# Attention probabilities made twice: scores recomputed with the keys on the partitions, less the maximum, in place of turning the probabilities

**Trace summary.** The page is one execution under the profiler, slowest core; times in us unless marked ns, Lnnn a source line. Parts: engine busy times, 40 slices in busy tenths (PEclk is TensorE's granted clock), DMA queues, the critical chain, the costliest instruction groups (busy, mean ns, idle before and its releaser), DMA issues. The chain is left out here.

```text
span 4826.4 us, 84581 instructions
## 1 busy us (share of the span) xinstructions
PE 4047.1 (84%) x34010; PEld 3165.5 (66%) x34010; DVE 2191.7 (45%) x4945; ACT 994.2 (21%) x1930; POOL 973.7 (20%) x1020
## 2 busy tenths in 40 slices
PE   5999768787769999999569997788868699999993
PEld 3444556665439999999444444566654499999993
DVE  3334165554555444444433332655536544444444
ACT  2233234333110000000123322433331100000001
POOL 0035044442210010000000440444412101000000
PEclk9999888788879999999779998887879799999997
DMA  7465323321538989998564654233224299988994
GB/s 256 161 225 189 90 62 86 75 47 43 183 110 239 269 247 256 261 258 254 159 229 150 232 182 102 62 72 72 56 74 157 99 271 260 261 254 256 263 260 154
DMA packets 822396, 836.63 MB, mean 173 GB/s; under 512 B 91800, under 2 KB 667352, under 8 KB 815868
## 3 DMA queue, kind: packets, MB, share of 16 engines
q1 hardware_dynamic: 740540, 711.23, 49.3%
q10 hardware_dynamic: 69856, 80.89, 5.0%
q0 software_dynamic: 11616, 38.94, 3.5%
HBM read 698.83 MB, written 132.10 MB: 172 GB/s over the span
## 5 line engine op out<-in xcount | busy, mean ns | idle before, releaser
L2341 PE MATMUL ffn_hb<-ffn_xT,ffn_w 128*128 128x144 f32 x8192 | 1092.1, 293 | 64.9 <-issue 52.3
L2341 PEld LDWEIGHTS ffn_hb<-ffn_xT,ffn_w 128*128 128x128 f32 x8192 | 1057.7, 196 | 73.7 <-issue 58.1
L442 PE MATMUL front_acc<-front_w,front_xmT 128*128 128x512 f32 (+2 forms) x2304 | 873.9, 539 | 26.5 <-DVE front_xmT L635 25.4
L442 PEld LDWEIGHTS front_acc<-front_w,front_xmT 128*128 128x128 f32 x2304 | 436.7, 191 | 450.2 <-issue 433.1
L2349 PE MATMUL ffn_acc<-ffn_hT,ffn_w 128*128 128x144 f32 x4096 | 548.8, 287 | 0.0
L2349 PEld LDWEIGHTS ffn_acc<-ffn_hT,ffn_w 128*128 128x128 f32 x4096 | 520.2, 190 | 0.8
L2389 ACT ACTIVATE ffn_en<-ffn_hb 128x144 f32<-128x144 f32 x256 | 74.6, 291 | 1574.0 <-PE ffn_hb L2341 1574.0
L2488 DVE TENSOR_TENSOR ffn_hT<-ffn_en,ffn_hb 128x144 f32<-128x144 f32 x256 | 77.8, 304 | 604.9 <-ACT ffn_en L2389 604.4
L2273 POOL DMA_INDIRECT ffn_xe<-scratch_xhat,ffn_g_idx x34 | 34.6, 1019 | 1469.0 <-DVEq L2443 1469.0
L2062 PE MATMUL mixer_acc<-mixer_wout,mixer_oT 128*128 128x512 f32 x576 | 254.3, 600 | 0.0
L2412 DVE TENSOR_SCALAR_CACHE_REDUCE ffn_junk<-ffn_row,ffn_pair 128x128 f32<-128x128 f32 (+2 forms) x324 | 245.5, 758 | 6.5 <-DVE ffn_yp L2461 5.1
(11 more groups left out here) (316 smaller groups left out, 5290.1 us busy)
## 6 DMA issues: line engine op xcount, KB each, us to landing
ffn_w<-in_w_e SPq DMA_DIRECT2D x768, 512.0 KB, 6.4
x_res<-in_w_mod SPq DMA_DIRECT2D x32, 1024.0 KB, 5.3
x_res<-scratch_proj SPq DMA_DIRECT2D x36, 768.0 KB, 6.5
scratch_proj<-front_out ACTq DMA_DIRECT2D x90, 256.0 KB, 2.1
ffn_row<-scratch_affT SPq DMA_DIRECT2D x36, 576.0 KB, 6.5
front_w<-in_w_mod SPq DMA_DIRECT2D x8, 2048.0 KB, 9.1
front_w<-in_w_in ACTq DMA_DIRECT2D x8, 2048.0 KB, 10.4
scan_qk<-scratch_qkv SPq DMA_DIRECT2D x16, 1024.0 KB, 10.1
```

Of the source, the lines that this page charges most:

```text
L442: mm = pe.matmul(acc[:, U % 2, 0:size], xmT[:, k, t * P:(t + 1) * P], w[:, n % 2, k, 0:size], start=k == 0, stop=k == KD - 1)
L2341: mm = pe.matmul(hb[:, b, i * CAP:(i + 1) * CAP], w[:, r, k, :], xT[:, s, k, :], start=k == 0, stop=k == KD - 1)
```

**Starting point.**

| what | number |
|---|---|
| profiled execution, its own time | 4828.48 us |
| its span in the trace | 4826.4 us |
| TensorE matmul busy | 4047.1 us (84%) |
| TensorE weight loads busy | 3165.5 us (66%) |
| VectorE busy | 2191.7 us (45%) |
| ScalarE busy | 994.2 us (21%) |
| GpSimd busy | 973.7 us (20%) |
| mean granted clock of TensorE | 0.896 of full speed |

**Reference program.**

```python
qa = concat([q_nope, axial_rope(q_rope), q_rope])     # 64 + 32 + 32 = 128
k_lat = concat([k_nope, axial_rope(k_rope), zeros])   # 1024 latent keys
k_ctx = concat([k_nope_c, zeros, kr_c])               # 128 cached keys
ka, va = concat([k_ctx, k_lat]), concat([v_c, v])
s = einsum('bqhd,bkhd->bhqk', qa, ka) * scale
o = einsum('bhqk,bkhd->bqhd', softmax(s), va)
```

**Modification.** The probabilities are no longer turned. Scores with queries on the partitions are still made, but only for their maximum, which VectorE takes straight from the PSUM banks. The maximum of each query is turned into a row by a small product with the identity, and VectorE writes that row under the queries as a 97th component; the keys get -1 there. A second product, with the keys as the stationary side, gives the turned scores less the maximum, and ScalarE's exponential reads them from PSUM and writes the turned probabilities. The sum comes from a column of ones beside the values (65 columns for 64). Queries are kept in two versions (rotated for the latent keys, raw for the cached and context keys), so that the contraction has 96 or 97 rows instead of 128. VectorE also reads the product with the values from PSUM, so each bank of scores is now given free by VectorE (`drained`), each bank of probabilities by ScalarE (`taken`). The column of ones, the layouts and the loads follow; that plain part is cut here.

```diff
                 dve.memset(ka[:], 0.0).then_inc(own, step())
+                dve.wait_ge(own, step.n)
+                dve.memset(ka[:, :, :, QD:QD + 1], -1.0).then_inc(own, step())
...
+                            dve.memset(values[:, :, :, VD:], 1.0).then_inc(own, step())
...
-    def key_parts(n):
-
-        return [(0, P)] if unit(n)[1] == 0 else [(0, 512), (512, 512), (1024, P)]
-
-    turn = {}
+    def key_tiles(n):
+
+        return [[0]] if unit(n)[1] == 0 else [[2, 3, 4, 5], [6, 7, 8, 9], [1]]
+
+    turn, taker = {}, []
+
+    def next_turn(key, engine):
+
+        turn[key] = len(taker)
+        taker.append(engine)
+
     for j in range(TILES + 2):
         for name, t in (("project", j - 1), ("latent", j), ("queries", j - 2)):
             if 0 <= t < TILES:
-                turn[name, t] = len(turn)
+                next_turn((name, t), "act")
     for i in range(2 * UNITS + 2):
-        name, n = ("scores", (i + 1) // 2) if i % 2 or i == 0 else ("prob", i // 2 - 1)
-        for c in range(len(key_parts(n)) if n < UNITS else 1):
-            turn[name, n, c] = len(turn)
-
-    def last_turn(name, n):
-
-        return turn[name, n, len(key_parts(n)) - 1 if n < UNITS else 0]
+        if i == 1:
+            next_turn(("row", 0), "dve")
+        if i % 2 or i == 0:
+            n = (i + 1) // 2
+            for c in range(len(key_tiles(n)) if n < UNITS else 1):
+                next_turn(("scores", n, c), "dve")
+        else:
+            n = i // 2 - 1
+            for c in range(len(key_tiles(n))):
+                if c == len(key_tiles(n)) - 1 and n + 1 < UNITS:
+                    next_turn(("row", n + 1), "dve")
+                next_turn(("prob", n, c), "act")
+
+    def taken_count(i):
+
+        return sum(x == taker[i] for x in taker[0:i + 1]) + 1
...
+                def ring_bank(key):
+                    i = turn[key]
+                    pe.wait_ge(drained if taker[i - 2] == "dve" else taken, taken_count(i - 2))
+                    return ring[:, i % 2, :]
+
                 def weigh_values(b, u):
-                    h, t = unit(u)
-                    pe.wait_ge(taken, last_turn("prob", u) + 2)
-                    j0, nk = (0, 1) if t == 0 else (1, 9)
-                    for k in range(nk):
-                        mm = pe.matmul(b[:, P:P + VD], probT[:, k * P:(k + 1) * P], kv[:, h % 2, KEYS_W + (j0 + k) * VD:KEYS_W + (j0 + k + 1) * VD],
-                                       start=k == 0, stop=k == nk - 1)
+                    h = unit(u)[0]
+                    tiles = sum(key_tiles(u), [])
+                    pe.wait_ge(taken, taken_count(turn["prob", u, len(key_tiles(u)) - 1]))
+                    for k, j in enumerate(tiles):
+                        mm = pe.matmul(b[:, P:P + VD + 1], probT[:, u % 2, k * P:(k + 1) * P], kv[:, h % 2, KEYS_W + j * (VD + 1):KEYS_W + (j + 1) * (VD + 1)],
+                                       start=k == 0, stop=k == len(tiles) - 1)
                     mm.then_inc(made, 1)
 
                 def scores(n):
                     if n >= UNITS:
-                        i = turn["scores", n, 0]
-                        pe.wait_ge(taken, i)
-                        weigh_values(ring[:, i % 2, :], n - 2)
+                        weigh_values(ring_bank(("scores", n, 0)), n - 2)
                         return
                     h, t = unit(n)
                     if t == 0:
                         pe.wait_ge(kv_in[h % 2], 32 * (h // 2) + 33)
                     pe.wait_ge(q_in[n % 4], 16 * (n // 4) + 17)
-                    k0 = 0 if t == 0 else P
-                    parts = key_parts(n)
-                    for c, (at, size) in enumerate(parts):
-                        i = turn["scores", n, c]
-                        pe.wait_ge(taken, i)
-                        mm = pe.matmul(ring[:, i % 2, 0:size], qT[:, n % 4, :], kv[:, h % 2, k0 + at:k0 + at + size], start=True, stop=True)
+                    parts = key_tiles(n)
+                    for c, tiles in enumerate(parts):
+                        b = ring_bank(("scores", n, c))
+                        version = 0 if tiles[0] > 1 else 1
+                        mm = pe.matmul(b[:, 0:len(tiles) * P], qT[0:QD, n % 4, version, :], kv[0:QD, h % 2, tiles[0] * P:(tiles[-1] + 1) * P], start=True, stop=True)
                         if c < len(parts) - 1 or n < 2:
                             mm.then_inc(made, 1)
                         else:
-                            weigh_values(ring[:, i % 2, :], n - 2)
-
-                def turn_prob(u):
-                    pe.wait_ge(exp_a, u + 2)
-                    for c, (at, size) in enumerate(key_parts(u)):
-                        i = turn["prob", u, c]
-                        pe.wait_ge(taken, i)
-                        for k in range(0, size, P):
-                            mm = pe.transpose(ring[:, i % 2, k:k + P], prob[:, u % 2, at + k:at + k + P], ident)
+                            weigh_values(b, n - 2)
+
+                def turn_max(n):
+                    b = ring_bank(("row", n))
+                    pe.wait_ge(max_v, n + 2)
+                    pe.matmul(b[0:QD + 1, 0:P], mx[:, n % 2:n % 2 + 1].to_broadcast([P, QD + 1]), ident, start=True, stop=True).then_inc(made, 1)
+
+                def turned_scores(u):
+                    h = unit(u)[0]
+                    pe.wait_ge(drained, taken_count(turn["row", u]))
+                    parts = key_tiles(u)
+                    for c, tiles in enumerate(parts):
+                        if c == len(parts) - 1 and u + 1 < UNITS:
+                            turn_max(u + 1)
+                        b = ring_bank(("prob", u, c))
+                        version = 0 if tiles[0] > 1 else 1
+                        for k, j in enumerate(tiles):
+                            mm = pe.matmul(b[:, k * P:(k + 1) * P], kv[0:QD + 1, h % 2, j * P:(j + 1) * P], qT[0:QD + 1, u % 4, version, :], start=True, stop=True)
                         mm.then_inc(made, 1)
 
                 def attend(i):
+                    if i == 1:
+                        turn_max(0)
                     if i % 2 or i == 0:
                         scores((i + 1) // 2)
                     else:
-                        turn_prob(i // 2 - 1)
+                        turned_scores(i // 2 - 1)
...
+                        x = qst[:, t % 2].rearrange("p (h c) -> p h c", h=H_MLA)
+                        for version, at, rows in ((0, 0, slice(0, QD)), (1, 0, slice(0, NOPE)), (1, NOPE, slice(QD, P))):
+                            dst = T["qT"][:, version, at:at + rows.stop - rows.start, t * P:(t + 1) * P]
+                            act.dma_start(dst.rearrange("h p c -> p h c"), x[rows]).then_inc(q_out[t % 2], 16)
 
                 def load_query(n):
                     h, t = unit(n)
-                    act.dma_start(qT[:, n % 4, :], T["qT"][h, :, t * P:(t + 1) * P]).then_inc(q_in[n % 4], 16)
-
-                def scores(n):
-                    if n == 0:
-                        act.wait_ge(q_out[0], 16 * 5 + 1)
-                        act.wait_ge(q_out[1], 16 * 4 + 1)
-                        for u in range(3):
-                            load_query(u)
-                    if 1 <= n <= UNITS:
-                        u = n - 1
-                        w = P if unit(u)[1] == 0 else 9 * P
-                        act.wait_ge(max_v, u + 2)
-                        act.activation(prob[:, u % 2, 0:w], prob[:, u % 2, 0:w], ACT.Exp, bias=mx[:, u % 2:u % 2 + 1], scale=MLA_SCALE,
-                                       accum_out=den[:, u % 2:u % 2 + 1]).then_inc(exp_a, 1)
-                    if n < UNITS:
-                        parts = key_parts(n)
-                        for c, (at, size) in enumerate(parts):
-                            i = turn["scores", n, c]
-                            act.wait_ge(made, i + 2)
-                            ins = act.activation(prob[:, n % 2, at:at + size], ring[:, i % 2, 0:size], ACT.Copy)
-                            if c < len(parts) - 1 or n < 2:
-                                ins.then_inc(taken, 1)
-                            else:
-                                act.activation(pv[:, n % 2], ring[:, i % 2, P:P + VD], ACT.Copy).then_inc(taken, 1)
-                        if n + 3 < UNITS:
-                            load_query(n + 3)
-                    else:
-                        i = turn["scores", n, 0]
-                        act.wait_ge(made, i + 2)
-                        act.activation(pv[:, n % 2], ring[:, i % 2, P:P + VD], ACT.Copy).then_inc(taken, 1)
-                    h, t = unit(n)
-                    if t == 2 and h + 1 < H_MLA:
-                        act.dma_start(kv[:, (h + 1) % 2, 0:KEYS_W], T["keys"][h + 1]).then_inc(kv_in[(h + 1) % 2], 16)
-                        act.dma_start(kv[:, (h + 1) % 2, KEYS_W:], T["vals"][h + 1]).then_inc(kv_in[(h + 1) % 2], 16)
-                    if n >= 3:
-                        store_head(n - 3)
```

(136 more changed lines are left out.)

**Forecast.** TensorE was taken to set the scan's pace, busy 45.78 of 60 us. Some 32 us for 64 longer units and 15 us of waits for VectorE led to 4880 us, between 4820 and 4940.

**Outcome.** Slower: a run takes 3.4% more time than it did.

The changed kernel takes 4999.23 us (median of 4 runs, 4998.03 to 5000.75) against 4835.27 us before: a ratio of 1.0345, 95% interval 1.0329 to 1.0362. It is slower by 164 us; 45 us were forecast, and the time lies above the forecast range.

What follows compares the result with a forecast made beforehand.

Steps and rivals of the forecast that it cites:

- The failed step: In the scan, TensorE waits directly for VectorE, also while doing the recurrences' work: 15 us put on that.
- the length of its reductions: On VectorE, per attention unit: one reduction of 1.35 us goes, three of about the same sum and two small steps come.
- The plain unit: One attention unit on TensorE, 6.42 us scores to scores: net 0.5 us longer, some 32 us over 64 units.
- the second products with the row: On TensorE per unit: products about 2.1 us, row 0.25, last part 0.6; about 3.0 against 2.3 for turns, plus 0.7.
- The scores' wait behind a long exponential: In each attention unit, scores no longer wait behind a long exponential on ScalarE, giving back about 0.2 us.
- The way to the other side: In the scan, a shorter maximum-to-probabilities chain removes waits and TensorE's gaps take the longer products: about 4790 us; faster by over 0.2%: chance 0.2.

**Why the prediction was wrong.**

**The main cause: TensorE now waits in place for VectorE, and its clock is low for longer.** Before, ScalarE freed the attention's PSUM banks; it was busy for 238 of 623 us of the scan. After, VectorE frees the banks of the scores and writes the row of the maximum, in between transposes and updates of the recurrences, each engine by a fixed list. With the row and the second products kept, but the banks freed by ScalarE and the row turned from a constant so that nothing of the attention on TensorE waited for VectorE, the kernel took 4891.59 us: a ratio of 1.0119 to before, where the whole change has 1.0345. In the scan that is 53.1 us per layer (711.0 to 657.9), 60% of the loss of 88.3. About 34 of the 53 us are idle time on TensorE. The other 19 are longer busy time for the same instructions; the mean granted clock was 0.76 and 0.77 in the two layers with the waits, 0.79 and 0.82 without. VectorE was also busy for 28 us less per layer in that kernel, but that is not where the gain shows: in the first layer, four of the recurrences' waits for VectorE grew from 37.1 to 48.5 us.

**How the 88.3 us per layer come about**, with the edits undone one after the other: 53.1 us the waits for VectorE with what follows them; 29.4 us the row's own product and its turn in the ring (657.9 to 628.5); 11.3 us the second products (628.5 to 617.2); less 5.5 us that the rest of the change saves (617.2 against 622.7). The shares hang on the order: with the products undone first, they make 37.8 us, and the waits and the row together 56.0. Each length is from one profiled execution whose two layers differ by up to 20 us, so the smaller shares are rough.

**The failed step.** The prediction saw that TensorE would wait for VectorE directly "also while it does the recurrences' work" and put 15 us on it for the whole kernel, without a sum behind it. Taking these waits away gave back 106 us (2 times 53.1). What the prediction gives of VectorE, a mean load of 32.41 of 60 us and the length of its reductions, does not say what stands ahead of a maximum in a fixed list. In the changed kernel a wait of 4.78 us arose where 6.2 us of transposes stood ahead of one, and in the first scan the scores waited 34.6 us for the maximum and 11.4 us for the row. Not all of that is new idle time: four of the recurrences' waits for VectorE fell from 55.9 us before to 37.1, and with the longer products in some of the gaps TensorE's idle time over the scan grew by only 13 to 17 us per layer.

The prediction also held no term for the clock. The trace has it at 0.99 in the 28 us up to the end of that wait and at 0.50 in the 24 us behind it; the values took 3.94 us instead of 2.12, and the unit 15.99 us instead of 7.26. Over the first scan the mean granted clock fell from 0.81 to 0.76, that is from 38% to 48% of the time at 1.2 GHz. The waits for VectorE are not all that stands behind the half clock: the kernel before has it too, and with the waits gone TensorE once ran at 0.50 for 16 us, of which it was busy for 15.74. What sets off each fall was not taken apart.

The Trainium skill's page "TensorE: Matmul & The Clock Gate" says, under "A second HAM failure mode: psum-queue depth-cycling", that in a measured bf16 kernel which goes through PSUM banks with small idle gaps between groups of matmuls the clock swings between its two levels and throughput is lost by it. This trace agrees with the swing: 0.99 and 0.50 on the two sides of a wait for a bank. The wait here is 4.78 us long; no run here shows what small gaps alone do.

**The plain unit was right in its mechanism and about half too small.** Forecast were 0.7 us more for the second products with the row, and 0.2 given back by the scores, so 32 us over 64 units. In a unit at full clock 0.87 and 0.04 were measured, so 0.84 net for 0.5; by that unit, an estimate for 64 units is 54 us. Over the whole scans, with the waits for VectorE taken away, a layer was still 35.2 us longer than before (657.9 against 622.7), 70 us for both. That kernel's 4891.59 us lies inside the forecast range. The scores' wait behind a long exponential had nothing to give back in the unit read for the forecast: they waited 0.25 us there, and not for the exponential. In the whole first scan of the kernel before they waited 8 times, 13.9 us in all, for ScalarE's copies; the changed kernel has the longer waits for VectorE in their place.

**The second products were the smaller part of the loss**, though the profile shows them as the largest new item: 112.4 us busy in the first scan where the turns had 56.8. Part of that is the same work at half clock. With the waits and the row gone, the products kept TensorE busy for 25 us more per layer than turns did, but 14 of these went into idle time, and the scan grew by 11.3 us. In that kernel with products a plain unit took 6.90 us against 6.42 before, and the scan 628.5 us against 622.7.

**The way to the other side** was that the shorter chain from maximum to probabilities lets TensorE take the longer products into its gaps, for about 4790 us. With the row and the waits for VectorE gone and the products kept, it did so in part: TensorE was idle for 112 us per layer against 138 before. But the scan was still 5.8 us longer than before, and the kernel took 4879.13 us. Only with turns for the products as well, which undoes the change's main step, the kernel took 4803.71 us, 0.53% less than before.

Open: the row's own 29.4 us. The part that shows in plain units is 0.41 us of 32 units a layer (7.31 us per unit with a constant row, 6.90 without), 13 us; about 7 us are idle time, and the rest is longer busy time that no run took apart.

**What to carry to other kernels.**

When PSUM banks change hands, look at what else the new engine does between two drains, not at its share of busy time: here a bank freed by an engine with long steps in its list stopped TensorE for up to 9.7 us, behind steps of 2 us and less that stood in a row. Add what the clock takes behind such a stop, which the trace books as busy time: here 19 us of busy time came with 34 us of idle time. To test a coupling, give the wait to an idle engine or a constant and leave the work where it is; moving the wait by half a step may only find it another place.

**What the runs showed that was not expected.**

The half clock outlasted the waits by far: after 4.78 us of idle time TensorE stood at 0.50 for 24 us, in which it was idle for 2.51 us in a second wait for VectorE and busy for 20.80 us.

A shorter contraction saved nothing: six instructions of scores took 2.30 us with 96 rows and 2.33 us with 128. The Trainium skill's page "TensorE: Matmul & The Clock Gate", section "LDWEIGHTS (loading the stationary operand)", says that the load goes by columns and not by the contraction's rows; the loads here agree, 190 ns at the median in both kernels.

In both kernels that left out the row and kept the products, the experts, which the edit doesn't touch, took about 22 us more per layer than in the changed kernel (961 and 963 us against 941 in the first layer). The trace puts it on six gaps ahead of the first product of the experts' loop, with no releaser; the first row is the kernel without row whose scores ScalarE drains, the second the changed kernel (us in total, times, longest):

```profile
PE ffn_hb L2352 <- issue: 52.6, 6, 8.9
```

```profile
PE ffn_hb L2373 <- issue: 26.7, 6, 5.1
```

What makes these gaps longer was not tried. For this reason the scans are compared above, not the totals alone.
